# Smaller TensorE products in the S5 phase of a hybrid decoder layer: four column groups, grouped array forms, fp32 sample values

**Profiler page.** One profiled execution on the slowest core, in us unless ns is written; L12 is line 12 of the kernel. 1 busy time (PEld: TensorE's weight loads), 2 busy tenths in 40 slices (PEclk: granted clock), 3 DMA queues, 4 the chain that ended last, 5 costly groups with the idle time before them and its releaser, 6 DMA issues.

```text
span 1221.1 us, 23996 instructions
## 1 busy us (share of the span) xinstructions
PE 1186.1 (97%) x9676; PEld 1136.9 (93%) x9676; DVE 817.7 (67%) x1520; ACT 509.7 (42%) x852; POOL 166.4 (14%) x138
## 2 busy tenths in 40 slices
PE   7999999999988999998999999999999999999996
PEld 7988888998887999898999999999999999999995
DVE  6895767475888546798636864587448844786555
ACT  5411111246747515765413541354225521554335
POOL 5210000000000143300210012001200030001352
PEclk9999999999989999999999999999999999999998
DMA  7431322526426400312272227322641255122512
GB/s 292 110 120 46 87 72 81 176 90 176 128 90 225 178 9 27 141 51 55 64 268 97 63 54 243 122 55 65 212 161 53 55 183 183 53 62 64 191 41 100
DMA packets 82910, 138.74 MB, mean 114 GB/s; under 512 B 24992, under 2 KB 50592, under 8 KB 82792
## 3 DMA queue, kind: packets, MB, share of 16 engines
q1 hardware_dynamic: 82800, 137.21, 35.1%
HBM read 96.67 MB, written 39.50 MB: 112 GB/s over the span
## 4 chain that ended last, share of the span: by engine, by line
PE 86%; DVE 9%; ACT 3%; issue 2%; DMA 1%; SPq 0%; ACTq 0%; DVEq 0%
PE psum L1883 31%; PE psum L1855 15%; PE psum L1588 14%; PE psum L1966 6%; PE psum L1607 6%; PE psum L1654 4%; PE psum L1577 1%; PE psum L1705 1%; PE psum L1701 1%; DVE XL L2113 1%; DVE R L2480 1%; PE psum L1689 1%; DVE wl L2528 1%; PE psum L1665 1%; PE psum L1772 1%
## 5 line engine op out<-in xcount | busy, mean ns | idle before, releaser
L1883 PE MATMUL psum<-XH,wh 128*128 128x258 f32 x640 | 181.3, 283 | 1.7 <-ACT ub L1293 1.4
L1883 PE MATMUL psum<-XH,wl 128*128 128x258 f32 x640 | 181.0, 283 | 0.0
L1883 PE MATMUL psum<-TR,wh 128*128 128x258 f32 x640 | 180.9, 283 | 0.0
L1883 PE MATMUL psum<-XL,wh 128*128 128x258 f32 x640 | 179.9, 282 | 0.0
L1539 POOL TENSOR_TENSOR wl<-raw,wh 128x512 fp32r<-128x512 f32 (+2 forms) x36 | 57.7, 1608 | 567.9 <-ACT wh L1242 557.2
L1883 PEld LDWEIGHTS psum<-XH,wh 128*128 128x128 f32 x640 | 121.0, 189 | 2.3 <-issue 2.3
L1855 PE MATMUL psum<-AH,wl 128*128 128x344 f32 x384 | 123.1, 320 | 0.0
L1855 PE MATMUL psum<-AL,wh 128*128 128x344 f32 x384 | 123.1, 320 | 0.0
L1855 PE MATMUL psum<-AH,wh 128*128 128x344 f32 x384 | 122.9, 320 | 0.0
L1883 PEld LDWEIGHTS psum<-XL,wh 128*128 128x128 f32 x640 | 121.5, 190 | 0.1
L1883 PEld LDWEIGHTS psum<-XH,wl 128*128 128x128 f32 x640 | 120.9, 189 | 0.0
(11 more groups left out here) (384 smaller groups left out, 2826.8 us busy)
## 6 DMA issues: line engine op xcount, KB each, us to landing
raw<-in_w_up SPq DMA_DIRECT2D x44, 512.0 KB, 3.9
ub<-rscr SPq DMA_DIRECT2D x16, 516.0 KB, 4.7
rscr<-ub SPq DMA_DIRECT2D x16, 516.0 KB, 3.5
raw<-in_w_dn SPq DMA_DIRECT2D x32, 256.0 KB, 3.0
raw<-in_w_units SPq DMA_DIRECT2D x15, 512.0 KB, 5.0
fscr<-st SPq DMA_DIRECT2D x10, 516.0 KB, 3.0
R<-in_xT SPq DMA_DIRECT2D x8, 516.0 KB, 6.5
RS<-rscr SPq DMA_DIRECT2D x8, 516.0 KB, 4.7
```

The lines of the kernel that those rows point to most:

```text
L1883: ins = nc.tensor.matmul(psum[:, bank, 0:QW], a[:, k * P:(k + 1) * P], x, start=(start and p_ == 0), stop=(stop and p_ == 2), skip_group_c ...
```

**Timings so far.**

| | us |
|---|---|
| median of 3 runs | 1221.6 (1221.28 to 1222.02) |
| profiled execution | 1222.84 |
| its span, first to last instruction | 1221.1 |
| TensorE busy | 1186.1 (97%) |
| VectorE busy | 817.7 (67%) |
| ScalarE busy | 509.7 (42%) |
| GpSimd busy | 166.4 (14%) |

**Computes.**

```python
proj = x @ w_in                      # q | f | values | g | u, 512 columns each
o_A  = HGRN2(q, f, values, g)        # 4 heads of 128, chunkwise, gated linear recurrence
o_B  = S5(u)                         # 32 groups of 16 channels, 64 complex states each
#   h_t = a h_{t-1} + b u_t;  y = Re(C h) + d_skip * u;  gelu, then a sigmoid GLU
x = LayerNorm(alpha * x + concat(o_A, o_B) @ w_out)
x = LayerNorm(alpha * x + ConvFFN(x))
```

**Patch.** Three edits, and what they need:

1. Kernel products: pair r writes to PSUM partitions 32r to 32r+15, in 128 columns, so that the four pairs use four column groups of the array; the loop runs over i outside r. KS takes the shape 128 x 2 x 128, with the pair on the partitions. The copy into TM takes four transfers for each time shift in place of one. `d_skip` is loaded in four pieces to the same partitions, and a fourfold identity is built.
2. Output products: in a half, all TM products come first, then all CA products.
3. Values of the sample tokens: fp32 products of x (loaded again, XS) with the unsplit weights that lie in V, 8 rows of the contraction by four blocks of 128 columns, each block in a column group of its own. The block is now the first of the values, behind the last step of set 0, since later blocks overwrite V; in set 3 two fillers stand where it was. Its result goes to DRAM in four stores, and the load of head 0's inputs waits for block 7.

```diff
-    ("11", "1", "1", "3", "3", "6 wvl", "1", "1"),
+    ("11", "1", "1", "3", "3", "6 wvl", "1", "1 v"),
     ("v 1 v", "1", "1", "1 v", "3", "1 v 2", "1", ""),
     ("v 1", "1", "1", "1 v", "3", "1 v 2", "1", ""),
-    ("v 1", "1", "1", "v", "3", "8", "1", ""),
+    ("v 1", "1", "1", "2", "3", "8", "1", ""),
-    values = iter(range(NC + 1))
+    values = iter([NC, *range(NC)])
...
+            sp.wait_ge(dconsts, 1)
+            for r in range(PR):
+                sp.dma_start(dk[32 * r:32 * r + 16, :, :], dskip.rearrange("j (c r q) -> r j c q", r=PR, q=2)[r]).then_inc(small_in, 16)
...
+            sp.dma_start(XS[:, :, :], xT[:, :, TP:T].rearrange("k p n -> p k n")).then_inc(xs_in, 16)
...
                     for s in range(L):
-                        sp.dma_start(TM[16 * (7 - s):16 * (8 - s), :, 16 * s:P], KS[:, :, 0:P - 16 * s]).then_inc(t_in, 16)
+                        for r in range(PR):
+                            sp.dma_start(TM[16 * (7 - s):16 * (8 - s), 2 * r:2 * r + 2, 16 * s:P],
+                                         KS[32 * r:32 * r + 16, :, 0:P - 16 * s]).then_inc(t_in, 16)
...
                     if c == 0:
-                        sp.wait_ge(*filled(("values", NC, "")))
+                        sp.wait_ge(*filled(("values", NC - 1, "")))
...
-                    sp.dma_start(vscr, Vs[:, :]).then_inc(vs_out, 16)
+                    for j in range(4):
+                        sp.dma_start(vscr[:, P * j:P * j + P], Vs[32 * j:32 * j + NS, :]).then_inc(vs_out, 16)
...
+                        if c == NC:
+                            pe.wait_ge(row_in[k], 32)
+                            for j in range(4):
+                                last = nc.tensor.matmul(u.ps[32 * j:32 * j + NS, 0:P], XS[:, k, :], V[:, k, P * j:P * j + P],
+                                                        start=(k == 0), stop=(k == KD - 1))
+                            continue
...
-                    for r in range(PR):
-                        for i in range(2):
+                    for i in range(2):
+                        for r in range(PR):
                             for q in range(2):
-                                last = nc.tensor.matmul(u[q].ps[0:16, r * P:(r + 1) * P], bb[i][lo:lo + SS, r, :],
+                                last = nc.tensor.matmul(u[q].ps[32 * r:32 * r + 16, 0:P], bb[i][lo:lo + SS, r, :],
...
                         for n, pair in enumerate(pairs):
                             for e, g in enumerate(pair):
-                                nc.tensor.matmul(o[e], TM[:, g, :], U[:, g, 0:NS + NL], start=True, stop=False)
+                                nc.tensor.matmul(o[n][e], TM[:, g, :], U[:, g, 0:NS + NL], start=(n == 0), stop=False, skip_group_check=True)
+                        for n, pair in enumerate(pairs):
                             for i in range(2):
...
+            me(dve.memset(dk[:, :, :], 0.0))
+            me(dve.memset(psum[:, 6:8, 0:P], 0.0))
...
+                    do(TT(eye16[:, :], ident[:, 0:16], ident[:, 32:48], ALU.add))
+                    do(TT(eye16[:, :], eye16[:, :], ident[:, 64:80], ALU.add))
+                    do(TT(eye16[:, :], eye16[:, :], ident[:, 96:112], ALU.add))
...
-                    me(dve.tensor_copy(KS[:, q:GC:2, :], ps[0:16, :].rearrange("p (g n) -> p g n", g=4)), fr)
-                    v = KS[:, q:GC:2, 0:16]
-                    tv = ta5[0:16, 0:64].rearrange("p (g n) -> p g n", g=4)
...
-                    do(TT(v, v, tv, ALU.add), k_ready)
+                    me(dve.tensor_copy(KS[:, q, :], ps[:, 0:P]), fr)
+                    me.sync()
+                    do(STT(KS[:, q, 0:16], eye16[:, :], dk[:, c, q:q + 1], KS[:, q, 0:16], ALU.mult, ALU.add), k_ready)
```

More of the change, by code:

```diff
@@ L473, in layer @@
         ds_ = [sb(f"ds{i}", [P, PR, NS], F32, pa) for i in range(2)]
-        KS = sb("KS", [16, GC, P], F32, pa)
+        XS = sb("XS", [P, KD, NS], F32, pa)
+        KS = sb("KS", [P, 2, P], F32, pa)
         pm = ExitStack()
@@ L478, in layer @@
         Ysb = sb("Ysb", [P, GC, NS + NL], F32, pa)
-        dk = sb("dk", [16, G], F32, pa)
+        dk = sb("dk", [P, HEADS, 2], F32, pa)
+        eye16 = sb("eye16", [P, 16], F32, pa)
         sm = sb("sm", [P, 28, G // 2], F32, pa)
@@ L555, in layer @@
         small_in, consts, dconsts, lbd, lbe = sems("small_in consts dconsts lbd lbe")
+        xs_in = sem("xs_in")
         row_in = [sem(f"row_in{i}") for i in range(KD)]
@@ L795, in _ @@
                 load_x(k)
-            for src, dst in ((lbl, lbt[:, 0, :]), (normg, ng[:, :]), (lnp, ln_sb[:, :, :]), (dskip, dk[:, :])):
+            for src, dst in ((lbl, lbt[:, 0, :]), (normg, ng[:, :]), (lnp, ln_sb[:, :, :])):
                 sp.dma_start(dst, src).then_inc(small_in, 16)
+            sp.wait_ge(dconsts, 1)
+            for r in range(PR):
+                sp.dma_start(dk[32 * r:32 * r + 16, :, :], dskip.rearrange("j (c r q) -> r j c q", r=PR, q=2)[r]).then_inc(small_in, 16)
             for c in range(2):
@@ L864, in _ @@
                     else:
-                        sp.wait_ge(vs_out, 16)
+                        sp.wait_ge(vs_out, 64)
                     sp.dma_start(VB[:, :, :], vscr[:, c * P:(c + 1) * P].partition_broadcast(P)).then_inc(vb_in, 16)
@@ L1112, in _ @@
                     ps, fr = use((kind, c, ""))
-                    me(act.activation(V[:, c, :] if c < NC else Vs[:, :], ps[0:P if c < NC else NS, :], ACT.Copy), fr)
+                    me(act.activation(V[:, c, :] if c < NC else Vs[:, :], ps if c < NC else ps[:, 0:P], ACT.Copy), fr)
                 elif kind == "s5_w":
@@ L1648, in _ @@
                 elif kind == "values":
-                    cols = slice(c * P, c * P + P) if c < NC else slice(TP, T)
+                    cols = slice(c * P, c * P + P)
                     u = Use((kind, c, ""))
+                    if c == NC:
+                        pe.wait_ge(xs_in, 16)
                     for k in range(KD):
+                        if c == NC:
+                            pe.wait_ge(row_in[k], 32)
[3 more added lines that the diff above has]
+                            continue
                         pe.wait_ge(wv_lo, k + 1)
                         for p_, (x, w) in enumerate(((XH, WVH), (XH, WVL), (XL, WVH))):
-                            last = nc.tensor.matmul(u.ps[0:P if c < NC else NS, :], x[:, k, cols], w[:, k, :],
+                            last = nc.tensor.matmul(u.ps, x[:, k, cols], w[:, k, :],
                                                     start=(k == 0 and p_ == 0), stop=(k == KD - 1 and p_ == 2))
@@ L1694, in _ @@
                     pe.wait_ge(h5_ready, c + 1)
-                    pe.wait_ge(t_in, 16 * L * (c + 1))
+                    pe.wait_ge(t_in, 16 * L * PR * (c + 1))
                     for q in (step[2],):
                         u = [Use((kind, c, q + e)) for e in range(2)]
-                        for n, pair in enumerate(zip(Y_GROUPS[q], Y_GROUPS[q + 1])):
-                            o = [x.ps[:, n * (NS + NL):(n + 1) * (NS + NL)] for x in u]
+                        pairs = list(zip(Y_GROUPS[q], Y_GROUPS[q + 1]))
+                        o = [[x.ps[:, n * (NS + NL):(n + 1) * (NS + NL)] for x in u] for n in range(len(pairs))]
+                        for n, pair in enumerate(pairs):
                             for e, g in enumerate(pair):
-                                nc.tensor.matmul(o[e], TM[:, g, :], U[:, g, 0:NS + NL], start=True, stop=False)
+                                nc.tensor.matmul(o[n][e], TM[:, g, :], U[:, g, 0:NS + NL], start=(n == 0), stop=False, skip_group_check=True)
+                        for n, pair in enumerate(pairs):
                             for i in range(2):
@@ L1704, in _ @@
                                     r, lo = g // 2, SS * e
-                                    last = nc.tensor.matmul(o[e], CA[i][lo:lo + SS, r, 1:L + 1, :].rearrange("p t j -> p (t j)"),
-                                                            H5[i][lo:lo + SS, r, 0:NS + NL], start=False, stop=(i == 1))
+                                    last = nc.tensor.matmul(o[n][e], CA[i][lo:lo + SS, r, 1:L + 1, :].rearrange("p t j -> p (t j)"),
+                                                            H5[i][lo:lo + SS, r, 0:NS + NL], start=False, stop=(i == 1), skip_group_check=True)
                                     if i == 1 and n == len(Y_GROUPS[q]) - 1:
@@ L2124, in _ @@
                     me(split(wl[k - 1][:, part], raw[k - 1][:, part], wh[k - 1][:, part]), lo_done)
-            dve.wait_ge(small_in, 64)
+            dve.wait_ge(small_in, 16 * (3 + PR))
             me(TT(lbt[:, 1, :], lbt[:, 0, :], lbt[:, 0, :], ALU.subtract), lbd)
```

6 lines of the change are left out of this document (2 added, 4 removed).

**Outcome.** Change in run time: +0.29%.

The changed kernel takes 1225.28 us (median of 17 runs, 1222.08 to 1228.87). Its ratio to the kernel before is 1.0029, with an interval of 1.0021 to 1.0036: slower by 3.5 us. It also varies more from run to run than the kernel before: of the 17 runs of that one beside it, 16 lay between 1220.85 and 1223.19, and one took 4045.57 us, of which no trace was kept; 19 more beside the first experiment lay between 1220.29 and 1224.49. The profiled execution took 1225.28 us with a span of 1223.5, against 1221.1 before.

A forecast was written before the change was run, and what follows sets the result against it. TensorE was taken to bound the S5 phase. Set 0's stall +7.85, outputs -0.83 and -3 x 0.83, kernel products -3 x 1.28, sample values -0.8, clock +1.2 and +0.7 gave +1.8: 1223.4 us, range 1213.3 to 1227.5.

The forecast's parts named there:

- its last 0.7: HGRN2 phase, TensorE idle 3 us ahead of 313 us without its two fillers: +0.7 us for half clock (nothing to 1.7).
- The cause: Set 0 of S5: SyncE issuing 32 TM transfers delays the output product by 7.85 us, TensorE standing about 9 us.
- The time of an issue: TM transfers on SyncE: 0.60 us each at any size, 0.65 us from one to the next.
- The rival of small transfers that issue faster: TM transfers on SyncE: 0.48 us apart gives 1217.7 us, 0.37 apart no stall and 1213.1 us; chance 0.35.
- the second rival: TM transfers on SyncE: issues slow to 0.75 us apart in a long train, 1228.5 us; chance 0.12.
- The kernel products: S5 phase, TensorE: a set takes 0.58 us in place of 1.86, saving 1.28 a set, 5.1 in all.
- The rival of strict order: TensorE passes start in strict order: kernel products save nothing, sample values take 3.8 us, total 1230.2 us; chance 0.08.
- The output products: First half of each S5 set: four fewer form changes at 0.21 us save 0.83 a set, 3.3 in all.
- The clock: After set 0's stall TensorE runs at half speed for 2 to 3 us, costing 1.2 us.
- These cost nothing: SyncE: a finished unit's store and a weight unit's load behind TM's transfers, due some 20 us later, cost nothing.
- VectorE was waiting for the kernel products: S5 phase: VectorE waits for these products, so the changed KS copies only bring transfers forward; nothing counted.
- The fillers in set 3: Two projection parts of 1.42 us each take the sample values' old place on TensorE, adding 2.84 us.

The follow-up runs named there:

- the first experiment: The whole change with KS in its old layout, gathered by eight VectorE copies a set, TM built by 8 transfers; 1213.41 us, 0.9932 of the kernel before.

**Why the prediction came out as it did.**

The prediction was 1223.4 us with a range of 1213.3 to 1227.5; 1225.28 lies in it. The median is 1.9 us above the forecast and 3.7 above the kernel before, past the 2.4 that were counted as no change. The chances, 0.36 for faster, 0.32 for same and 0.32 for slower, had hardly named a direction. The mechanism was the forecast's own, but that the sum came so close is in good part luck. The S5 phase was forecast at +1.1 us (the sum without its last 0.7) and measured +4.4: 0.55 more for the stall, 1.2 for the clock, 1.4 for a term that was put at nothing. The HGRN2 phase was forecast at +0.7 and measured -2.1. These errors all but cancel.

**The cause** was named as SyncE's issuing, and is shown: with one edit, the same transfers on two queues, the stall and 11.1 us go away.

**The time of an issue**, 0.60 us at any size, held: 593 ns (median) for transfers of 2 to 16 KB. From the first issue to the start of the last 20.6 us passed, where the prediction had 20.35, so set 0's output came 8.4 us later in relation to its kernel products, against 7.85. The rival of small transfers that issue faster is refuted by that row. The Trainium skill (DMA: Bandwidth & Descriptors, Anatomy of one DMA) gives some 50 ns for the dispatch on GpSimd's path; SyncE's queue is another one, so the 593 ns neither confirm nor refute that figure, and it was of no use for this estimate. The issues of a long train didn't get slower: 21.21 and 21.25 us for the two trains shown, 0.66 from one to the next; the 0.75 of the second rival is not there.

**The kernel products** take 0.59 us against 0.58. The rival of strict order would have left them at 1.86. It took more from the Trainium skill (TensorE: Matmul & The Clock Gate, The mechanism) than that section states: it has matmuls start and end in program order, not each one end before the next starts, and it describes products on different tiles that run at once. Sixteen products of two passes in 0.59 us on eight places are four rounds, so passes of different places ran side by side, and the third rival falls with that one row. It falls with the sample values too: 1.86 us for 64 instructions.

**The output products** saved 0.8 us in sets 1 and 2, as worked out from the 0.21 us of a change of form, and the grouping alone measured 3.1 against 3.3. The Trainium skill says (TensorEngine Tiling (Array Packing), Key Properties) that a switch between tile modes requires the array to drain; the rows fit that, and put the price at 0.21 us.

**The clock** is the first term that was too small. It was 1.2 us for set 0, from a half clock that had lasted 2.0 us past the restart in the earlier trace rows. After this idle stretch it lasted through 5.7 us of work with a mean of 0.56. The first half of the outputs took 5.5 us (82.48 to 87.98) where 3.1 are due at the full clock: 2.4 us. The kernel before with 32 transfers lost 2.6 and 2.2 us behind its two stalls, of 9.8 and 5.0 us. The stretch in the earlier trace rows, with an idle of 1.42 us, was a poor measure for those.

**"These cost nothing"** is the step that failed: the store of a finished unit and the load of a weight unit, queued behind the train. In sets 0 to 2 it is right. In set 3 it isn't. The chain of work around that place, kernel after (start, length):

```profile
215.64 0.59 SPq L836
...
216.28 0.58 SPq L775
...
216.90 4.97 DMA raw<-in_w_units
...
221.90 0.02 ACT wh L1047
221.92 0.94 issue
222.86 0.90 ACT Ysb L1134 x2
...
223.90 0.70 PE psum L1720 x4
```

ScalarE's timeline at the same place:

```profile
221.90 1.06 ACT L1047 ACTIVATE wh<-raw 128x1024 fp32r<-128x1024 f32 x1 [4.35 <-DMA raw<-in_w_units]
```

The last of the train is followed by the store, the store by the load of weights, which lands at 221.9. ScalarE has the split of these weights ahead of its copy of the outputs, and TensorE needs that copy for the second half of set 3's output: it waited 1.41 us. From the first to the second half of set 3's output 6.2 us pass, and 4.6 and 4.7 in the two experiments with a short train (eight transfers, two queues). I had asked when these weights were due to TensorE, some 20 us after. I had not asked what stands behind them on ScalarE, which takes its work in order as well.

**"VectorE was waiting for the kernel products"** was too generous as well. In set 1 it was, for 5.7 us, but in sets 2 and 3 for only 0.4. So set 3's train began 2.8 us after its kernel products where 1.7 were reckoned, and 0.4 us of the 1.6 to spare were left. It cost nothing, narrowly.

**The fillers in set 3** were priced at 2.84 us. The distance that they were part of came out as forecast, 25.5 us from set 3's kernel products to its output against 25.6. But with the gather the fillers aren't what sets it: in the version with eight transfers this distance is 26.4 with them (181.1 to 207.5) and 26.3 without (182.8 to 209.1), since TensorE then waits for VectorE. Without the gather this was not tried. The saving of the kernel products is shortened for the same reason, about 3 us in place of 5.1, as soon as VectorE has the gather to make.

**The HGRN2 phase** was forecast at +0.7, from the cover that the two parts gave ahead of the second head's output. That place did become worse: the clock is halved there. The window of the kernel after:

```profile
316.00:319.50 3.50, 3.38 (x16) 3.41 (x17) 3.42 (x5) 0.00 (x0) 0.00 (x0) 0.51 0.07 19
```

Before, the same stretch had the full clock, though the next 3.5 us did not. From the start of the third head's level 0 to the end of the second head's output the delay grew by 1.5 us, from 3.0 to 4.5. But in return the stretch 345 to 350.2, which the earlier trace rows show at 0.50, had the full clock:

```profile
345.00:350.20 5.20, 5.07 (x96) 4.30 (x94) 5.06 (x11) 1.89 (x4) 0.00 (x0) 1.00 0.13 44
```

So over the phase 2.1 us were gained where 0.7 were to be lost, and that with a pause of 2.70 us in it (last section). The experiment with the grouping alone, which changes nothing in that phase, gained 1.9 there as well: a difference of this size can come from where the half clock falls, and need not tell of an edit. What moves the half clock was not tried.

The balance, S5 phase: +8.4 for the stall, +2.4 for the clock, +1.4 for the late weights, -0.8 for the output in each of the four sets, -1.2 in each of the sets 1 and 2 for the kernel products, +2.1 for the sample values with their change of form, -4.3 in set 3 between kernel products and output: 8.4 + 2.4 + 1.4 - 3.2 - 2.4 + 2.1 - 4.3 = +4.4. Measured: 184.5 - 180.1 = +4.4. The kernel products of set 0 are in the +8.4.

**What to carry to other kernels.**

A layout that makes a product cheaper also sets how many transfers have to take it apart: count these, multiply by the time of one issue on their queue, and compare the result with the time until their reader; if it doesn't fit, split them over two queues or let an engine gather the data first, and both took back some 11 us here. For what stands behind a long train of transfers, don't ask only when its reader is due, but what else that reader's engine has queued behind it. And a saving on TensorE is worth its full size only as long as the engine that hands it its next operand isn't the one that is late: here 5.1 us on TensorE were about 3.

**What the runs showed of the hardware.**

A transfer from one on-chip buffer to another takes SyncE 0.59 to 0.60 us to issue in the median, in quarters of 2 to 16 KB as in wholes of 8 to 64 KB, where a store of a few rows takes 0.33. The large store directly behind a train took 0.58, elsewhere 0.34. Two queues issued side by side, 594 and 615 ns a transfer in the median, nearly the 593 of one alone.

Small fp32 products on different row and column groups of the array run side by side, both instructions of each: 32 instructions in 0.59 us on eight places, 64 in 1.86 on four.

After 10 us of idle TensorE the granted clock stayed near its lower level through nearly 6 us of work, and cost 2.4 us beside the stall.

In the HGRN2 phase of the profiled run TensorE paused for 2.70 us and the timeline names no releaser:

```profile
335.51 0.48 PE L1598 MATMUL psum<-XL,wh 128*128 128x344 f32 x2 [2.70 <-issue]
```

All six experiments that move the sample values have such a pause too, at a product of a projection unit 101 to 103 us behind HGRN2's first level 0: 0.8, 1.1, 1.4, 1.6, 1.6 and 2.2 us. The kernel before and the three experiments that leave the block in its place have none there. In all seven traces a single packet of the queue for instructions stands 2 to 3 us before the pause ends (the page counts 78 such packets in 1223.5 us, one in 16), behind 2 us or more in which the DMA engines were nearly full. The view of the DMA, kernel after, 333.0 to 333.5 us (packets, MB, share of the 16 engines):

```profile
q8 instruction: 1, 0.02, 12.7%
```

So the pause may be a late fetch of TensorE's instructions, and its place comes with the third edit. That is inferred and was not tried, and whether it is behind the larger spread of the changed kernel's times stays open.
